# A latent norm moved between state products, and loads and splits put in another order, in a hybrid attention step on eight cores

### What is the reference?

```python
shift, scale, gate = split(silu(c) @ w_ada + b_ada)
h = x * (1 + scale) + shift
cq, ckv, kr, g_mla, gq, gk, gv, glr, g_gla = split(h @ w_in)
q = rms_norm(cq, q_norm_g) @ w_uq                 # 8 heads, 64 + 32 (rotary)
ckv = rms_norm(ckv, kv_norm_g); kr = rope(kr)     # the latent keys
log_a = log_sigmoid(glr @ w_gate_up + b_gate) / 16
mla = softmax(q_nope @ (ckv @ w_uk) + q_rope @ kr) @ (ckv @ w_uv)   # prompt: causal; sample: paged cache
# the gated linear part, token by token: state = exp(log_a) * state + k v^T; out = q @ state
y = layer_norm(ALPHA * x + gate * (concat(mla * silu(g_mla), rms_norm(gla) * silu(g_gla)) @ w_out))
```

### What was edited?

The sample's latent sum of squares (`sample_latent_norm`) goes from ahead of all KX products to between the halves of block 2. The splits of block 1 go ahead on ScalarE, in among the suffix decays; on VectorE those of blocks 3 and 4 go behind the sample's state. GpSimd's sum of decayed keys goes from between the decays to between the level products, and the mask's copy and the product of the own tokens go ahead. At the start the first half of the token blocks is loaded ahead of the weights, each of the two weight slices has a semaphore of its own, and the first token part is split ahead of the weights. The load of the constants goes behind those of the tokens. On VectorE the first seven blocks' `columns_out` run together behind the gate weights' fold. The state's load counts on another semaphore.

```diff
--- before.py
+++ after.py
@@ -386,9 +386,13 @@
             else:
                 engine.wait_ge(S(f"w_a_x_in{part}"), 32)
 
-        def w_a_arrived(engine, part):
-
-            engine.wait_ge(S(f"w_a_x_in{part}"), 32 if part else 16)
+        def w_a_arrived(engine, part, ks=range(2)):
+
+            if part:
+                engine.wait_ge(S(f"w_a_x_in{part}"), 32)
+            else:
+                for k in ks:
+                    engine.wait_ge(S(f"w_a_in{k}"), 16)
 
         def x_part(i, part):
 
...
@@ -425,15 +429,16 @@
             load(pack[:], a["pack"], "pack_in")
             for j in range(2):
                 load(w_scale[0][:, 4 * j:4 * j + 4, :], a["w_scale"][:, 0, 4 * j:4 * j + 4, :], f"scale_in0{j}")
-            load_w_a(0)
-            for j in range(2):
-                load_x(768 * j, 768, f"x_in0{j}")
-            load(cst[:], a["cst"], "cst_in")
+            load_x(0, 768, "x_in00")
+            for k in range(2):
+                load(w_a[:, k, :], a["w_a"][:, k, :], f"w_a_in{k}")
+            load_x(768, 768, "x_in01")
             for part in range(1, 4):
                 load_scale(part)
                 load_w_a(part)
                 load_x(1536 * part, 1536, f"w_a_x_in{part}")
             load_x(D * 6, D, "x_in6")
+            load(cst[:], a["cst"], "cst_in")
             load(w_gu[:], a["w_gu"], "w_gu_in")
             load(pt[:], a["pt"], "w_gu_in")
             for j in range(4):
...
@@ -452,7 +457,7 @@
                     sp.wait_ge(S("hO_ready"), 1)
                 load(x_tok[:, i, :], a["x_tok"][:, i, :], "x_tok_in")
             sp.wait_ge(S("z_parts"), len(BLOCK_PARTS))
-            load(state, a["state"], "late_in")
+            load(state, a["state"], "w_uq_in")
             load(w_uq, a["w_uq"], "w_uq_in")
             load(w_c[2], a["w_c2"], "w_c_in2")
             load(turned, a["turned"].rearrange("p (a m) -> p a m", a=2), "late_in")
...
@@ -538,6 +543,19 @@
                 if i >= 6 and part == 0:
                     pe.wait_ge(S("z_plain"), i - 5)
                 out = banks[:, z_bank(i), 0:ZW]
+                if u == 0:
+                    pe.wait_ge(S("U_hi"), 1)
+                    for k in range(2):
+                        pe.wait_ge(S("w_hi_ready"), k + 1)
+                        mm(out, hT_hi[:, 0, k, :], w_hi[k], start=(k == 0), stop=False)
+                    pe.wait_ge(S("U_lo"), 1)
+                    for k in range(2):
+                        mm(out, hT_lo[:, 0, k, :], w_hi[k], start=False, stop=False)
+                    for k in range(2):
+                        pe.wait_ge(S("w_lo_ready"), k + 1)
+                        last = mm(out, hT_hi[:, 0, k, :], w_lo[k], start=False, stop=False)
+                    last.then_inc(S("z_parts"), 1)
+                    return
                 pe.wait_ge(S("U_lo"), u + 1)
                 for k2 in range(2):
                     k = 2 * part + k2
...
@@ -723,7 +741,7 @@
                 last = turn(banks[:, 5, P * j:P * j + P], zA[:, 0, P * j:P * j + P])
             last.then_inc(S("kT_done"), 1)
 
-            pe.wait_ge(S("w_uq_in"), 16)
+            pe.wait_ge(S("w_uq_in"), 32)
             pe.wait_ge(S("cqT_ready"), 2)
             for hp in range(H // 2):
                 bank, at_q = (0, hp) if hp < 3 else (2, 0)
...
@@ -736,8 +754,9 @@
                 last = mm(banks[:, 2, OWN_AT:OWN_AT + H * ROPE], cqT[:, kk, 0:P], w_uq[:, kk, H * NOPE:H * QK], start=(kk == 0), stop=(kk == 1))
             last.then_inc(S("q_done"), 1)
 
-            pe.wait_ge(by_dve, at("state_ready", 2))
-            mm(sm(4), ones[:], s_sq).then_inc(by_pe, 1)
+            def sample_latent_norm():
+                pe.wait_ge(by_dve, at("state_ready", 2))
+                mm(sm(4), ones[:], s_sq).then_inc(by_pe, 1)
 
             def cumulated(hp):
 
...
@@ -761,7 +780,7 @@
             def latent_queries():
                 take("ql")
                 pe.wait_ge(S("KHT_half"), 4)
-                pe.wait_ge(S("late_in"), 16 * 5)
+                pe.wait_ge(S("late_in"), 16 * 4)
                 pe.wait_ge(S("q_copied"), 3)
                 for hp in range(H // 2):
                     for par in range(2):
...
@@ -786,7 +805,7 @@
                 last.then_inc(S("gram_done"), 1)
 
             def sample_queries_rotary():
-
+                pe.wait_ge(by_dve, at("s_ssq"))
                 for half in range(2):
                     for kk in range(2):
                         for j in range(4):
...
@@ -835,7 +854,7 @@
                     last.then_inc(S("own_done"), 1)
 
             between = {(1, 1): [lambda: cumulated(0)],
-                       (2, 0): [lambda: own_gate(range(0, 2))],
+                       (2, 0): [sample_latent_norm, lambda: own_gate(range(0, 2))],
                        (2, 1): [lambda: cumulated(1), sample_queries_rotary, lambda: own_gate(range(2, 4))],
                        (3, 0): [sample_turned, lambda: own_gate(range(4, 6))],
                        (3, 1): [lambda: own_gate(range(6, KT)), lambda: pass_c(2, 1)],
...
@@ -1186,25 +1205,30 @@
                 pool.wait_ge(S("E_ready"), i + 1)
                 out = kd0[:] if i == 0 else zA[:, i, 0:GK]
                 g.tensor_tensor(out, zA[:, i, 0:GK], E_r[i % 2], ALU.mult).then_inc(S("kd_ready"), 1)
-                if i >= 1:
-                    pool.wait_ge(S("kd_ready"), i + 1)
-                    if i == 1:
-                        step(g.tensor_copy(kdsum[:], out))
-                    elif i < T - 1:
-                        settle()
-                        step(g.tensor_tensor(kdsum[:], kdsum[:], out, ALU.add))
+
+            def keys_summed(i):
+                pool.wait_ge(S("kd_ready"), T)
+                settle()
+                if i == 2:
+                    step(g.tensor_tensor(kdsum[:], zA[:, 1, 0:GK], zA[:, 2, 0:GK], ALU.add))
+                else:
+                    last = g.tensor_tensor(kdsum[:], kdsum[:], zA[:, i, 0:GK], ALU.add)
+                    if i < T - 1:
+                        step(last)
                     else:
-                        settle()
-                        g.tensor_tensor(kdsum[:], kdsum[:], out, ALU.add).then_inc(S("kdsum_ready"), 1)
+                        last.then_inc(S("kdsum_ready"), 1)
 
             for part in range(4):
                 x_arrived(pool, 0, part)
-            pool.wait_ge(S("st_ready"), 2)
+            pool.wait_ge(S("sc_ready"), 4)
             for part in range(4):
                 ks = slice(2 * part, 2 * part + 2)
                 step(g.tensor_tensor(hO[:, ks, 0:P], x_part(0, part), sc[:, ks, 0:1].to_broadcast([P, 2, P]), ALU.mult))
             settle()
+            pool.wait_ge(S("st_ready"), 2)
             g.tensor_tensor(hO[:, :, 0:P], hO[:, :, 0:P], sh[:, :, 0:1].to_broadcast([P, KT, P]), ALU.add).then_inc(S("hO_ready"), 1)
+            pool.wait_ge(S("sums_in"), 32)
+            g.tensor_copy(mask[:].rearrange("p l i -> p (l i)"), mask_in).then_inc(S("mask_ready"), 1)
             rotary_key(0)
             rotary_key(1)
             rotary_key(2)
...
@@ -1217,9 +1241,6 @@
             rotary_key(7)
             for i in range(1, T):
                 decayed_keys(i)
-            pool.wait_ge(S("sums_in"), 32)
-            g.tensor_copy(mask[:].rearrange("p l i -> p (l i)"), mask_in).then_inc(S("mask_ready"), 1)
-
             qr, hf = q_rope.rearrange("p (h e) -> p h e", h=H), ROPE // 2
             pool.wait_ge(S("q_copied"), 3)
             pool.wait_ge(S("kr_ready"), T)
...
@@ -1234,12 +1255,15 @@
 
             pool.wait_ge(S("es_ready"), 4)
             pool.wait_ge(S("kT_ready"), 1)
+            pool.wait_ge(S("mask_ready"), 1)
             for lv in range(LEVELS):
                 s = P >> (lv + 1)
                 for hp in range(2):
                     last = g.tensor_tensor(halves_of(Xl[:, lv, hp, :], s)[:, :, 0, :], halves_of(kT[:, hp, :], s)[:, :, 0, :],
                                            halves_of(es[:, hp, lv, :], s)[:, :, 0, :], ALU.mult)
                 last.then_inc(S("Xk_ready"), 1)
+                if lv:
+                    keys_summed(lv + 1)
 
             pool.wait_ge(S("idx_ready"), 1)
             pool.wait_ge(S("KX_done"), 5)
...
@@ -1300,8 +1324,8 @@
 
             def weights_hi(part):
                 act.wait_ge(S("sc_ready"), part + 1)
-                w_a_arrived(act, part)
                 for k in range(2 * part, 2 * part + 2):
+                    w_a_arrived(act, part, (k,))
                     f(w_hi[k], w_a[:, k, :], ACT.Copy, scale=sc[:, k, 0:1]).then_inc(S("w_hi_ready"), 1)
 
             def plain_out(i):
...
@@ -1309,10 +1333,9 @@
                 f(zA[:, i, :], banks[:, z_bank(i), 0:ZW], ACT.Copy).then_inc(S("z_plain"), 1)
 
             scale_copied(0)
+            turned_hi(0)
             for part in range(4):
                 weights_hi(part)
-                if part == 0:
-                    turned_hi(0)
                 for i in range(1, 6):
                     turned_hi(6 * part + i)
```

(51 more changed lines are left out.)

### What did one profiled run look like?

One profiled execution on the slowest core, in us unless ns is written; L12 is line 12 of the kernel. 1 busy time (PEld: TensorE's weight loads), 2 busy tenths in 40 slices (PEclk: granted clock), 3 DMA queues, 4 the chain that ended last, 5 costly groups with the idle time before them and its releaser, 6 DMA issues.

```text
span 246.8 us, 4717 instructions; the slowest of 8 cores (245.0 to 246.8 us)
## 1 busy us (share of the span) xinstructions
PE 214.7 (87%) x1874; PEld 161.1 (65%) x1874; DVE 115.6 (47%) x266; ACT 98.9 (40%) x225; POOL 46.7 (19%) x98
## 2 busy tenths in 40 slices
PE   0459999999989994299999979999999899999980
PEld 0157897975779454296768955868866887856650
DVE  0051452514489907700067247555853556621175
ACT  4132344414487769021070042557971543300010
POOL 2000000002757789061500600001000000000000
PEclk9999999999999999579999999999999999999998
DMA  6999999955999998500018499092024994000002
GB/s 122 289 347 296 326 325 339 313 187 186 297 274 295 311 367 225 229 1 3 0 46 297 157 274 337 3 287 98 0 88 170 255 270 162 0 3 0 3 0 86
DMA packets 9445, 44.84 MB, mean 182 GB/s; under 512 B 1744, under 2 KB 2768, under 8 KB 7248
## 3 DMA queue, kind: packets, MB, share of 16 engines
q1 hardware_dynamic: 8976, 41.93, 53.7%
q0 software_dynamic: 448, 2.62, 3.6%
HBM read 43.67 MB, written 0.87 MB: 180 GB/s over the span
## 4 chain that ended last, share of the span: by engine, by line
PE 73%; DVE 12%; DMA 5%; ACT 5%; issue 3%; SPq 1%; DVEq 0%; ACTq 0%
PE banks L505 60%; PE banks L981 7%; PE banks L508 6%; DMA s_RX<-x_T 5%; DVE s_RX_parts L1749 2%; DVE s_RA L1653 1%; ACT s_RH_parts L1279 1%; DVE s_RG L1651 1%; DVE s_attT L1822 1%; DVE s_RB_parts L1754 1%; ACT s_RA_parts L1279 1%; DVE s_RG L1802 1%; DVE s_RG L1662 1%; ACT s_RA L1279 1%; SPq L414 1%
## 5 line engine op out<-in xcount | busy, mean ns | idle before, releaser
L505 PE MATMUL banks<-s_RA_parts,s_RH_parts 128*128 128x432 f32 x192 | 42.8, 377 | 3.5 <-DVE s_RH_parts L1602 3.5
L505 PEld LDWEIGHTS banks<-s_RA_parts,s_RH_parts 128*128 128x128 f32 x192 | 36.8, 197 | 8.2 <-DVE s_RH_parts L1602 3.6
L981 PE MATMUL banks<-s_RB_parts,s_RA_parts 128*128 128x256 f32 x112 | 24.3, 315 | 0.0
L1602 DVE TENSOR_TENSOR s_RH_parts<-s_RX,s_RH_parts 128x256 fp32r<-128x256 f32 x32 | 11.6, 420 | 23.6 <-ACT s_RH_parts L1279 23.6
L981 PEld LDWEIGHTS banks<-s_RB_parts,s_RA_parts 128*128 128x128 f32 x112 | 19.0, 206 | 2.8 <-issue 2.3
L981 PE MATMUL banks<-s_RB_parts,s_RX_parts 128*128 128x256 f32 x56 | 16.5, 295 | 0.0
L505 PE MATMUL banks<-s_RH,s_hO 128*128 128x512 f32 x32 | 15.1, 604 | 0.0
L505 PE MATMUL banks<-s_RB,s_qt_mix 128*128 128x256 f32 (+1 forms) x48 | 14.9, 458 | 0.0
L1279 ACT ACTIVATE s_RH_parts<-s_RX 128x256 fp32r<-128x256 f32 x32 | 10.9, 405 | 9.5 <-DMA s_RX<-x_T 9.5
L1279 ACT ACTIVATE s_RH_parts<-banks 128x1024 fp32r<-128x1024 f32 x8 | 8.2, 1024 | 14.1 <-PE banks L505 9.8
L1279 ACT ACTIVATE s_ZA<-banks 128x256 f32<-128x256 f32 (+2 forms) x8 | 3.7, 466 | 24.2 <-PE banks L505 24.2
(11 more groups left out here) (285 smaller groups left out, 410.9 us busy)
## 6 DMA issues: line engine op xcount, KB each, us to landing
s_RB<-w_shift SPq DMA_DIRECT2D x4, 1024.0 KB, 24.0
s_RB<-w_c SPq DMA_DIRECT2D x2, 2048.0 KB, 14.1
s_RX<-x_tok SPq DMA_DIRECT2D x8, 512.0 KB, 20.6
s_RH<-w_c SPq DMA_DIRECT2D x2, 2048.0 KB, 18.4
s_RB<-w_gatec SPq DMA_DIRECT2D x2, 2048.0 KB, 10.8
s_RB<-w_out SPq DMA_DIRECT2D x2, 2048.0 KB, 14.5
s_RA<-w_scale SPq DMA_DIRECT2D x3, 1024.0 KB, 17.1
s_RX<-x_T SPq DMA_DIRECT2D x3, 768.0 KB, 20.2
```

The lines of the kernel that those rows point to most:

```text
L505: return nc.tensor.matmul(out, lhsT, rhs, start=start, stop=stop, skip_group_check=running)
L981: last = nc.tensor.matmul(out, v, w, start=(first and n == 0), stop=(i == T - 1 and k % 2 == 1 and n == 2), skip_group_check=True)
L1602: v.tensor_tensor(hT_lo[:, u % 8], x_part(i, part), hT_hi[:, u % 8], ALU.subtract).then_inc(S("U_lo"), 1)
```

### What were the times without the change?

| | before |
|---|---|
| time, median of 3 (lowest to highest) | 249.28 us (249.12 to 266.98) |
| profiled execution: its own time / its span | 248.57 us / 246.8 us |
| busy share of the span | PE 87%, PEld 65%, DVE 47%, ACT 40%, POOL 19% |
| the chain that ended last | PE 73%, DVE 12%, DMA 5%, ACT 5% |
| PE's longest waits | 8.2 us in two on the scale weights' load; 8.0 us in one on DVE L1771; 3.5 us in one on DVE L1602 |
| granted clock of PE, 92 to 98, 98 to 104, 104 to 110, 110 to 116 us | 0.97, 0.50, 0.68, 1.00 |
| the first loads | weights 432 KB in one piece, then tokens 2 x 384 KB |
| ACT's three query copies, ahead of the decay sums | 0.92 us |
| mean share of the DMA engines from 98 to 104, from 104 to 110 us | 0.73, 0.00 |

### What happened to the run time?

Run time went down by 4.5%.

| | before | after |
|---|---|---|
| time | 249.12 and 249.28 us, mean 249.2 | 237.77, 237.81 and 238.20 us, mean 237.9 |
| ratio, with its 95% interval | | 0.9548 [0.952, 0.9575] |
| profiled execution: its own time / its span | 248.57 / 246.8 us | 237.81 / 236.0 us |
| busy share of the span, PE, DVE, ACT, POOL | 87, 47, 40, 19% | 91, 50, 42, 19% |
| PE's waits on the sample's state | 8.0 us | none |

The account below looks back on a forecast made before the run. TensorE was taken to bound the kernel, its standing being what counts: 249.3 - 8.0 - 1.8 - 1.3 - 0.4 + 0.9 + 0.5 = 239.2, said as 239.8 us for a further small wait, range 237.0 to 243.5.

Parts of the forecast that it names:

- 8.0 us for moving the norm's product: Before the block products: moving the norm's product behind block 2's first half removes TensorE's whole wait for the state, 8.0 us.
- The clock: Block 1's products behind the old wait: without the idle stretch the granted clock stays up, 1.8 us back.
- The start: Kernel start: tokens ahead of weights bring the first matmul some 1.3 us earlier, and this lasts to the end.
- The shorter order of VectorE at the end of stage one: End of stage one: VectorE's shorter order may give 0.4 us.
- The costs: Losses set against the gains: 0.9 us for the decay sums' wait and 0.5 us for delayed transposed keys.
- The decay sums: Behind block 1's products: they wait 0.6 to 1 us, as ScalarE splits blocks 2 to 4 before copying the queries.
- The deferred sum: GpSimd's key sum, placed later: it has over 10 us of slack; no time was counted for it.
- block 1's split among the decays: ScalarE's suffix decays: block 1's split among them may delay the transposed keys by 0.5 us.
- small waits: No place named: some further small wait is likely, so 239.8 us was said where the sum gave 239.2.

### Why was the prediction right or wrong?

**The main cause, and the sum.** TensorE, which bounds this kernel, no longer stands 7.95 us for the sample's state ahead of the block products. The kernel took 249.2 us and takes 237.9, 11.3 less, ratio 0.9548 [0.952, 0.9575]; the forecast was 239.8, within 237.0 to 243.5. Between the two profiled executions the span fell by 10.8 us, and it splits so: 0.5 us of lead that is still there when the query products start (at 94.44, then at 93.90, 1.03 us both times); 8.5 us between them and the first block product, which are TensorE's wait of 7.95 us and the norm's product of 0.59; 1.9 us in block 1's 24 products (4.73 to 2.87 us), since the granted clock was 0.50 behind the wait (1.2 GHz) and is 1.00 now (2.4 GHz); less 0.2 for the norm's product in its new place. Together 10.7.

**The step that failed: 8.0 us for moving the norm's product.** The forecast took the whole wait off for one move: the tiny product that sums the squares of the sample's latent, the only one ahead of the block products that asks for the state, goes behind the first half of block 2, "when the state should be done". In size it is right: the state is done at 96.5 us and the product comes at 100.0. But the move does not carry it. With the product moved alone (and ScalarE's logarithm of its result behind the first decay sums), the kernel took 246.5 us, only 2.7 less (ratio 0.9893): TensorE then stood 4.18 us at the new place and lost the clock again. With the product put back and all else as after, it took 240.9: TensorE stood only 1.64 us. So the rest of the change is worth 8.3 us (249.2 to 240.9) by itself, the earlier start in it (0.7 to 0.8 us), and the product's move 3.0 on top of it. What the forecast left out is that the state itself has to come earlier, and does, by 6.9 us.

Three parts of the change were seen to bring it forward. With VectorE's splits of blocks 3 and 4 ahead of the state again, its last two instructions started 3.5 us later than after, in the mean over the eight cores; with GpSimd's sum of decayed keys and mask copy in the old place, 2.6 us later; with the old start, 1.1 us later. Beside GpSimd a block's second split on VectorE took up to 1.76 us, alone 1.23. Not all of this is needed: with the splits of blocks 3 and 4 ahead of the state again the kernel still took 238.2 us and TensorE stood 0.27 us, because the product's new place leaves 3.5 us of slack. Had the product stayed in its old place too, the wait there would be some 5 us (1.64 and 3.5), an estimate that no run tests.

The Trainium skill, "SBUF — State Buffer", section "SBUF: two separate sides", says that VectorE and GpSimd share one pair of ports, and that it is an exclusive lock between an instruction of GpSimd and one of VectorE that is in a two-port mode, or that has two SBUF inputs while GpSimd's reads SBUF. The traces agree: TENSOR_TENSOR on two SBUF tiles took 1.76 us in place of 1.23 beside GpSimd, and two TENSOR_SCALARs took 1.42 in place of 0.47, while the state's last two instructions, which read one operand from PSUM, took 0.61 us without GpSimd and also beside it (at 99.29 us, with the splits of blocks 3 and 4 ahead of the state).

**The clock: right.** Forecast 1.8 us, measured 1.86. The runs add that a short stand can do it too: after the same 1.64 us of waiting, four of eight cores fell to a granted clock of 0.50 for over 3 us (98.0 to 101.5 us on core 5) and took 4.2 to 4.5 us for block 1's products, four stayed at 1.00 and took 2.98.

**The start: about right in size, but part of it is given back.** The forecast let the first product come 1.3 us earlier and all of that last. By the mean over the eight cores the first product came 1.6 us earlier (14.27 to 12.69), 1.2 were left behind the first 18 products (the next one started at 18.74, not 19.93), and 0.8 at the end of the first stage (67.46 to 66.70). With the old start put back, all else as after, the stage ended at 67.78, and the kernel took 238.6 to 238.7 us: the start alone is worth 1.1 us of the stage. The first loss is TensorE's rate. Its weight loads took 330 ns at the start, as they did at a granted clock of 0.50 behind the old wait (0.33 us at 104.29), and 188 ns later; the change came at 17.5 to 20 us before and 16 to 19 after, and five of the eight cores ran longer at the slow rate than before. On core 5 it came at about 19 us both times, and its lead of 2.0 us became 2.0 x 188 / 330 = 1.1. Its weight loads from 17 to 18 us, before and then after (min/median/max ns), in a stretch for which the clock's column says 1.00:

```profile
L505 PEld LDWEIGHTS banks<-s_RA_parts,s_RH_parts x4: 330/330/330, 16.8 to 17.9; 128*128 128x128 f32 x4
```

```profile
L510 PEld LDWEIGHTS banks<-s_RA_parts,s_RH_parts x4: 330/330/330, 16.7 to 17.8; 128*128 128x128 f32 x4
```

The second loss is one that the forecast did not price: GpSimd's early product of the own tokens stretched VectorE's split of the last weights from 1.25 to 1.94 us and cost TensorE 0.35 us. With that product held back, the 66 products there took 13.19 us again (13.54 after). Three cores also waited 0.2 to 0.5 us for VectorE's split of the second weights.

**The shorter order of VectorE at the end of stage one: nothing.** Forecast 0.4 us. From the end of the first stage to the state's products it took 23.2 us both times (68.16 to 91.38, and 67.47 to 90.69).

**The costs: both too large.** The decay sums were to wait 0.6 to 1 us for the query copies. They did not: ScalarE was done with the splits at 96.55 us, not 98.24, because block 1's (1.25 us) had gone ahead into gaps between the suffix decays and the earlier start was still worth 0.5 us there. The forecast named the early split and the start, and left both out of this term. The deferred sum it called only harmless, but it brings time: with the sum of decayed keys and the mask's copy put back, the last suffix decay waited 1.13 us on GpSimd, the decay sums 0.59 us on ScalarE, and the kernel took 238.9 us. And block 1's split among the decays delayed the query products by 0.15 us, not 0.5. The gains of the start and of VectorE's order were 1.7 in the forecast against 0.7 at the end of the first stage on the cores profiled, and the costs 1.4 against 0.15, with 0.6 more allowed for small waits that did not come. They were off in opposite directions, so that the total came within 1.9 us is in part luck.

**Left open.** ScalarE's early split of block 1 (it starts at 88.6 us in place of 93.1) was never put back alone, so its share of the 6.9 us, and of the kernel's time, is not shown. The three parts above add up to 7.2 us already, but they were each taken out of the whole change, and may overlap.

### What carries over to other kernels?

If only the instruction that waits is moved, the wait moves with it: 7.95 us became 4.18. Price a change in the place of a consumer and one in the place of its producer apart, and ask which other engine the earlier start wakes beside the producer, since two small instructions took three times their time there. A lead won while TensorE is still at the slow rate is worth about half when that rate ends at the same time as before.

### What did the runs show of the hardware?

A stand of TensorE as short as 1.64 us lowered the granted clock to 0.50 on four of eight cores and left it at 1.00 on the other four, in one execution. The clock's column said 1.00 over the first products, while weight loads took the 330 ns that they take at 0.50; at the start the durations tell more than the column. The slow rate ended at 16 to 20 us, at a time of its own on each core, before and after, though the first product came 1.1 to 2.0 us earlier. The Trainium skill, "TensorE: Matmul & The Clock Gate", section "What's actually happening", says that the number of slow matmuls at the start varies from run to run; the traces here show a time of change that differs between the cores of one execution, from 16 to 19 us after the change.
